# Masks of a first-layer attention: from TensorE products to one VectorE instruction that also takes the row maximum

### What is the reference?

```python
def diff_attention(q, k, v, lam, k_valid):
    ...
        s = jnp.einsum('bqhcd,bkhcd->bhcqk', qb, k).astype(jnp.float32) * scale
        m = causal_mask(qi, idx, k_valid)
        p = jax.nn.softmax(jnp.where(m, s, NEG_INF), axis=-1)
        w = p[:, :, 0] - lam * p[:, :, 1]
        return jnp.einsum('bhqk,bkhe->bqhe', w.astype(v.dtype), v)
...
def mla_attention(qn, qr, kn, kr, v, k_valid):
    ...
        s = (jnp.einsum('bqhd,bkhd->bhqk', qnb, kn)
             + jnp.einsum('bqhr,bkr->bhqk', qrb, kr)).astype(jnp.float32) * scale
        m = causal_mask(qi, idx, k_valid)
        p = jax.nn.softmax(jnp.where(m, s, NEG_INF), axis=-1)
        return jnp.einsum('bhqk,bkhe->bqhe', p.astype(v.dtype), v)
```

### Which lines change?

VectorE's row maximum becomes one instruction that reads the scores in PSUM and the mask in SBUF, writes the negated, scaled and masked scores to e, and reduces them by minimum to the negated maximum. The exponential then works in place on e with scale -1. The mask products on TensorE are gone, and so is the separate scaling of the latent items' maxima. PSUM is released to the next scores by the VectorE instruction and no longer by the exponential; the wait for the free e buffer moves from ScalarE to VectorE.

```diff
@@ scores (TensorE)
-                        pe.wait_ge(exp_done, before + 1)
+                        pe.wait_ge(max_ready, before + 1)
...
                         if it["kind"] == "diff":
-                            pe.matmul(cols, dq[hd][c][:, q0:q0 + nq], dk[hd][:, ks], start=True, stop=True)
+                            mm = pe.matmul(cols, dq[hd][c][:, q0:q0 + nq], dk[hd][:, ks], start=True, stop=True)
                         else:
                             pe.matmul(cols, mqn[hd][:, q0:q0 + nq], mkn[hd][:, ks], start=True, stop=False)
-                            pe.matmul(cols, mqr[hd][:, q0:q0 + nq], kr[0][:, ks], start=False, stop=True)
-                        m0 = P + it["qb"] * T + bank * HALF_T
-                        mm = pe.matmul(cols, ident_bf[:, 0:nq], m_ab[:, m0:m0 + HALF_T], start=False, stop=True,
-                                       skip_group_check=True)
+                            mm = pe.matmul(cols, mqr[hd][:, q0:q0 + nq], kr[0][:, ks], start=False, stop=True)
@@ first_out (TensorE)
-                    pe.wait_ge(exp_done, attention.last_in_pair[t.pair] + 1)
+                    pe.wait_ge(max_ready, attention.last_in_pair[t.pair] + 1)
@@ exponentials (ScalarE)
                 act.wait_ge(max_ready, x + 1)
-                if it["m"] >= 2:
-
-                    act.wait_ge(pt_full, it["m"] - 1)
-                act.activation(as_wide(e_buf[it["m"] % 2][c][0:nq, :]), tiles_ps[pair][0:nq, :, 0:HALF_T], ACT.Exp,
-                               bias=neg_max[0:nq, x:x + 1], scale=MLA_SCALE if it["kind"] == "mla" else 1.0,
+                e = e_buf[it["m"] % 2][c][0:nq, :]
+                act.activation(e, e, ACT.Exp, bias=neg_max[0:nq, x:x + 1], scale=-1.0,
                                accum_out=row_sum[0:nq, x:x + 1]).then_inc(exp_done, 1)
@@ row_maxima (VectorE)
                 dve.wait_ge(scores_full, x + 1)
-                if it["kind"] == "diff":
-
-                    dve.tensor_reduce(neg_max[0:nq, x:x + 1], tiles_ps[pair][0:nq, :, 0:HALF_T], AX.XY, ALU.max,
-                                      negate=True).then_inc(max_ready, 1)
-                    return
-                read = mark(dve.tensor_reduce(row_max[0:nq, x:x + 1], tiles_ps[pair][0:nq, :, 0:HALF_T], AX.XY,
-                                              ALU.max))
-                dve.wait_ge(vec_step, read)
-                dve.tensor_scalar(neg_max[0:nq, x:x + 1], row_max[0:nq, x:x + 1], -MLA_SCALE, None, ALU.mult
-                                  ).then_inc(max_ready, 1)
+                if x == 0:
+
+                    dve.wait_ge(masks_in, 32)
+                if it["m"] >= 2:
+
+                    dve.wait_ge(pt_full, it["m"] - 1)
+                m0 = P + it["qb"] * T
+                dve.tensor_tensor_reduce(as_wide(e_buf[it["m"] % 2][c][0:nq, :]), tiles_ps[pair][0:nq, :, 0:HALF_T],
+                                         m_ab[0:nq, m0:m0 + T].rearrange("p (c n) -> p c n", c=2),
+                                         -MLA_SCALE if it["kind"] == "mla" else -1.0, -MASKED, ALU.add, ALU.min,
+                                         neg_max[0:nq, x:x + 1]).then_inc(max_ready, 1)
```

More of the change, by code:

```diff
@@ L421, in build @@
         N_SETS = sum(len(it["sets"]) for it in items)
-        row_max, neg_max, row_sum, inv_sum = (place(n, [P, N_SETS], F32) for n in
-                                                    ("row_max", "neg_max", "row_sum", "inv_sum"))
+        neg_max, row_sum, inv_sum = (place(n, [P, N_SETS], F32) for n in
+                                                    ("neg_max", "row_sum", "inv_sum"))
         o_sq, o_norm, o_raw = square, pre, [turned[:, i * NEAR:(i + 1) * NEAR] for i in range(2)]
```

### What does the profiler show before the change?

How to read it: one execution, slowest core, us unless ns; L and a number is a source line. 1 busy time by engine, 2 the same in 40 slices (tenths; PEclk the granted TensorE clock), 3 DMA queues, 4 the chain that set the end, 5 groups by cost and what they waited for, 6 DMA issues and landing times.

```text
span 1088.5 us, 18451 instructions; the slowest of 8 cores (1084.5 to 1088.5 us)
## 1 busy us (share of the span) xinstructions
PE 1036.1 (95%) x7470; PEld 988.9 (91%) x7470; DVE 701.0 (64%) x977; ACT 503.0 (46%) x843; POOL 218.6 (20%) x203
## 2 busy tenths in 40 slices
PE   5999999999999999998899999999999999868996
PEld 5999999999999999998577899999999999748973
DVE  5544542244444545657655899977698877767995
ACT  5422331232232223213544666665566665647993
POOL 0000000000001330000011354442344442101980
PEclk9999999999999999999999999999999999988999
DMA  9533433233243213213001977885577875599994
GB/s 251 153 97 91 121 100 78 62 95 97 86 126 100 78 59 97 79 30 97 20 22 57 279 242 216 253 270 173 167 232 222 261 262 164 163 300 267 281 294 146
DMA packets 66291, 168.36 MB, mean 155 GB/s; under 512 B 5152, under 2 KB 31776, under 8 KB 66080
## 3 DMA queue, kind: packets, MB, share of 16 engines
q1 hardware_dynamic: 66208, 167.20, 51.2%
HBM read 166.92 MB, written 0.26 MB: 154 GB/s over the span
## 4 chain that ended last, share of the span: by engine, by line
PE 81%; DVE 9%; issue 5%; DMA 2%; ACT 1%; POOL 1%; SPq 0%; POOLq 0%; DVEq 0%; ACTq 0%
PE tile L558 41%; PE tile L566 21%; PE tile L568 10%; DVE w_lo L1278 5%; PE aux L771 1%; PE tile L930 1%; DMA h<-x_t 1%; DMA raw<-w_gu 1%; PE aux L576 1%; PE tile L739 1%; PE aux L586 1%; PE aux L759 1%; ACT w_hi L996 1%; DVE neg_max L1525 0%; PE aux L690 0%
## 5 line engine op out<-in xcount | busy, mean ns | idle before, releaser
L996 ACT ACTIVATE w_hi<-raw 128x1024 fp32r<-128x1024 f32 (+2 forms) x173 | 183.3, 1062 | 357.1 <-PE tile L558 324.2
L558 PE MATMUL tile<-xg,w_hi 128*128 128x264 f32 x1760 | 289.6, 287 | 11.6 <-DVE xg L1288 10.8
L558 PEld LDWEIGHTS tile<-xg,w_hi 128*128 128x128 f32 x1760 | 245.8, 191 | 12.2 <-issue 11.5
L1278 DVE TENSOR_TENSOR w_lo<-raw,w_hi 128x1024 fp32r<-128x1024 f32 (+2 forms) x173 | 220.2, 1274 | 50.7 <-ACT w_hi L996 47.6
L566 PE MATMUL tile<-xg_near,w_hi 128*128 128x416 f32 x720 | 217.1, 367 | 2.6 <-DVE xg_near L1288 2.6
L568 PE MATMUL tile<-xg_near,w_lo 128*128 128x208 f32 x720 | 186.3, 259 | 0.0
L558 PE MATMUL tile<-xg,w_lo 128*128 128x264 f32 x880 | 178.4, 285 | 0.0
L1278 DVE TENSOR_TENSOR w_lo<-raw_more,w_hi 128x1024 fp32r<-128x1024 f32 (+1 forms) x90 | 125.5, 1400 | 21.6 <-ACT w_hi L996 19.3
L566 PEld LDWEIGHTS tile<-xg_near,w_hi 128*128 128x128 f32 x720 | 135.0, 188 | 3.7 <-DVE xg_near L1288 3.1
L568 PEld LDWEIGHTS tile<-xg_near,w_lo 128*128 128x128 f32 x720 | 137.6, 191 | 0.0
L558 PEld LDWEIGHTS tile<-xg,w_lo 128*128 128x128 f32 x880 | 136.7, 190 | 0.0
(11 more groups left out here) (261 smaller groups left out, 1457.6 us busy)
## 6 DMA issues: line engine op xcount, KB each, us to landing
raw<-w_gu SPq DMA_DIRECT2D x92, 512.0 KB, 4.3
raw_more<-w_gu SPq DMA_DIRECT2D x62, 512.0 KB, 4.8
raw<-w_dn SPq DMA_DIRECT2D x31, 704.0 KB, 5.1
raw_more<-w_dn SPq DMA_DIRECT2D x17, 704.0 KB, 5.9
raw<-w_ab SPq DMA_DIRECT2D x17, 512.0 KB, 3.8
raw<-w_abo SPq DMA_DIRECT2D x8, 512.0 KB, 4.2
w_tails<-w_gu SPq DMA_DIRECT2D x7, 512.0 KB, 7.9
raw_late<-w_gu SPq DMA_DIRECT2D x6, 512.0 KB, 11.3
```

What stands on the lines that cost most here:

```text
L558: mm = pe.matmul(pair[:, bank, 0:HALF_T], wt, x[:, part, bank * HALF_T:(bank + 1) * HALF_T], start=start and n == 0, stop=stop and n == 2)
L996: act.activation(hi, raw, ACT.Copy).then_inc(hi_ready, 1)
L1278: dve.tensor_tensor(lo, raw, hi, ALU.subtract).then_inc(lo_ready, 1)
```

### How fast was the old version?

| What | Value |
|---|---|
| time, median of 3 runs | 1089.39 us (1089.33 to 1090.36) |
| span of the profiled execution, slowest core | 1088.5 us |
| spans of the 8 cores | 1084.5 to 1088.5 us |
| busy over the span: PE, DVE, ACT | 95%, 64%, 46% |
| attention: first scores, last value product | 518.6 us, 589.7 us |
| 518 to 532 us: PE, DVE, ACT busy of 14.0 us | 10.88, 9.34, 7.28 us |
| 532 to 548 us: PE, DVE, ACT busy of 16.0 us | 15.56, 10.52, 8.56 us |
| 548 to 584 us: PE, DVE, ACT busy of 36.0 us | 33.16, 21.92, 17.74 us |
| score products of one bank in the chain (L739 x2) | 0.45 us, the next bank's start 0.56 us after |
| scaling of a row maximum (L1531), 8 times | 0.15 us each |
| granted TensorE clock, 518 to 600 us | 1.00 of full speed |

### What was expected?

The attention was taken as bound first by VectorE and ScalarE, then mostly TensorE, then TensorE waiting for GpSimd; 0.2 - 1.1 - 1.2 = -2.1 us gave 1087.3 us, range 1085.3 to 1090.3.

### Faster or slower?

New time over old: 0.9975, so close to no change.

| | before | after |
|---|---|---|
| time, median of 10 runs each, taken in turns | 1090.26 us (1088.84 to 1091.51) | 1087.76 us (lowest 1085.34) |
| ratio after to before | | 0.9975, 95% interval 0.9965 to 0.9984 |
| span of the profiled execution, slowest core | 1088.5 us | 1083.8 us |
| first scores to the end of the last value product | 73.0 us | 69.5 us |
| TensorE busy over the span | 1036.1 us | 1032.2 us |

The account below looks back on a forecast made before the run.

Parts of the forecast that it names:

- TensorE's mask products: In the attention, 48 mask products removed, each costing TensorE about 0.11 us, 5.3 us in all.
- the sum: Between 518 and 592 us, the attention's three parts added: 0.2 - 1.1 - 1.2 = -2.1 us.
- the latent heads: Four heads of about 8.5 us, TensorE waiting for the GpSimd rstd: -0.3 per head, -1.2 us.
- 0.1 for the shorter maximum: Per latent head, a slightly shorter maximum ahead of the GpSimd rstd was counted as 0.1 us saved.
- The mis-sized term: VectorE's instruction with mask operand, 528 written elements and accumulator read-out: 0.82 us estimated, 0.12 more per set.
- 0.18 us for a beat of two sets: Up to 531.84 us, after four masks gain about 0.3 us, three VectorE and ScalarE beats lose 0.18 each.
- the first part: Up to 531.84 us, where VectorE and ScalarE limit at 3.52 us per beat: net +0.2 us.
- The two differential heads: From 531.84 to 548.27 us, mostly TensorE: six masks off, one longer VectorE instruction, -0.54 per head, -1.1 us.
- The earlier release of PSUM: Claimed worth nothing, since PSUM does not hold the scores after the first beats.
- The rival: New instruction at 1.2 us, VectorE loop 4.5 us a beat, 1095 us; slower by over 0.2% had chance 0.13.

Follow-up runs that it names:

- the second comparison: The changed kernel timed again beside the kernel before, on the chip that also runs the masks four times: 1087.38 against 1089.67 us, ratio 0.9977 (0.9968 to 0.9986).

### Why was the prediction right in the main, and where its terms were off?

The prediction said 1087.3 us, 2.1 us faster than before, and that TensorE's mask products would be the gain. The kernel took 1087.76 against 1090.26 us, ratio 0.9975 (0.9965 to 0.9984). The mechanism held, but that the number came so close is in part luck: the attention, which the sum was made for, gained 3.5 us and not 2.1, by terms that were all off the same way, and the timing is too coarse to tell 2.1 from 3.5.

**The main cause is TensorE's time for the masks.** With the mask products left out and nothing in their place the attention takes 70.2 us instead of 73.0; the changed kernel takes 69.5, and 72.4 with the products put back. So they carry 2.8 to 2.9 of its 3.5 us. That is about half of the 5.3 us that 48 products cost TensorE; the rest was hidden behind VectorE, ScalarE and GpSimd.

**A mask product costs 0.11 us, not the 277 ns of its record.** The prediction read this from the spacing of the banks in the chain of the kernel before:

```profile
532.61 0.45 PE tile L739 x2
533.05 0.11 PE tile L744
533.17 0.45 PE tile L739 x2
```

It holds. With each product done four times, the first item's twelve more delay the first transposes by 1.35 us, 0.11 each. The Trainium skill, page "TensorE: Matmul & The Clock Gate", section "Back-to-back issue gap", gives N/2.4 + 2.5 ns for a product by itself at the high clock, by an estimate 112.5 ns for 264 columns; the trace agrees, at a granted clock of 1.00. The same section of the Trainium skill puts products in a stream with weight loads, as these are, below that formula at large N (about 131 ns at N=512); at 264 columns this trace shows nothing below it, and the measured 0.11 us decides.

**In the latent heads two of four masks are hidden.** The prediction held that TensorE waits there for a chain from the odd item's scores over VectorE to GpSimd, so that the even item's masks save nothing. It holds: without masks a head (from one product that spreads the GpSimd result to the next) is 0.22 us shorter, two products, and with four times the masks half of the addition disappears. A head of the changed kernel is 0.37 us shorter (8.53 to 8.14, 8.46 to 8.10): 0.22 by masks and the rest mostly by the scaling that is gone, which cost 0.18 us per head when it was put back alone. The prediction had 0.3 per head; its 0.1 for the shorter maximum is more than its own prices give, 0.12 us more against 0.15 less.

**The mis-sized term is the new VectorE instruction.** The prediction gave it 0.82 us, 0.12 more per set than the reduction. (Its 0.18 us for a beat of two sets has no working; by its own price it would be 0.24.) It takes 0.70 like the reduction, and its read-out of 0.08 us runs beside the next instruction. VectorE's order of time, before (526 to 530.5 us) and after (524.2 to 532 us):

```profile
526.89 0.70 DVE L1525 TENSOR_REDUCE neg_max<-tile 128x1 f32<-128x528 f32 x1
527.51 0.75 DVE L1553 SCALAR_TENSOR_TENSOR e<-e,inv_sum,e 80x528 f32<-80x528 f32 x1
```

```profile
524.50 0.70 DVE L1524 CUSTOM_DVE_ANT_0 e<-tile,m_ab 128x528 f32<-128x528 f32 x1
525.12 0.08 DVE L1524 DVE_READ_ACCUMULATOR2_ANT neg_max<- 128x1 f32 x1
525.12 0.76 DVE L1548 SCALAR_TENSOR_TENSOR e<-e,inv_sum,e 80x528 f32<-80x528 f32 x1
```

In both the next instruction starts 0.62 us after; VectorE pays nothing for the mask. The beats in which VectorE and ScalarE set the pace grow by 0.06 us (3.51 to 3.57, from one group of transposes to the next), not by 0.18. Of this 0.04 would be the exponential, 736 ns from SBUF against 698 from PSUM, which the prediction had not priced; no run has it alone. So the first part, up to the third group of transposes, lost nothing: it was forecast at +0.2 us and measured -0.27. The two differential heads gave -1.3 (forecast -1.1), the latent heads up to the last GpSimd spread -1.35 (forecast -1.2 for all of them), and the stretch behind them another -0.5 that the sum did not have. Of the last, 0.2 is seen with the masks alone left out, and 0.2 each is lost again with the late release of PSUM or the separate scaling put back.

**The earlier release of PSUM was said to be worth nothing.** The reason given was that after the first beats the scores are not held by it. That step fell: with the release alone put back behind the exponential, the attention is 0.36 us longer, 0.2 in the differential heads and 0.2 where the output products take over the PSUM pairs. The reading was right for the kernel before, where a weight load of the scores waits for the exponential once, 1.0 us; without the mask products the scores come sooner, and with the late release it waits five times, 2.5 us in all, and in the kernel before with the masks left out six times, 2.4 us. The prediction had no term for the output products. The timed ratio of that kernel, 0.9976 (0.9966 to 0.9985), can't be told from the changed one's.

**The parts do not simply add.** Of the 3.5 us, the masks alone give 2.8. The release and the scaling, each put back alone, take 0.36 and 0.72, together 1.1 where 0.7 is left. By an estimate from these, the new form costs 0.4 us elsewhere; 0.18 of it is seen up to the third transposes, where the changed kernel takes 12.93 us and the one with the masks left out 12.75. The rest was not taken apart.

**The rival, an instruction slow enough to make VectorE the limit and the kernel 1095 us, is out** by the 0.70 us.

**What stays open.** The shares above are those of the attention; in the timed kernel they are less clear. The attention is 3.5 us shorter, the timed kernel 2.7 and 2.5 us in two comparisons, each uncertain by 1 us. Each run also gave the spans of all eight cores, and their average scatters less than the slowest core does. By it, over the runs that the ratios use, the second comparison gives 3.2 us (2.7 to 3.6), and the kernel with every mask product four times, whose attention is 10.0 us longer, is 9.5 us longer (9.0 to 10.1). So most of such a change reaches the end. But with the masks left out it is 1.9 us (1.5 to 2.3) of 2.8, and with the scaling apart 1.4 (1.0 to 1.8) of 2.8: about 1 us is lost outside the attention in these two kernels, and no run shows why. In the profiled executions the stretch from the end of the last value product to the first projection of the window attention is 342.1 or 342.2 us on at least half of the cores of every kernel; what follows it varies by several microseconds between cores of one kernel. The granted clock there lies below full: before, it was 0.87 to 0.90 on the eight cores on average between 935 and 985 us.

### What carries over to other kernels?

The record of a pipelined product overstates it (276 ns here for 0.11 us); price it by the spacing of starts in the chain, and then ask for each place whether another engine's chain, here GpSimd's, hides it. A mask added where VectorE already reads the scores for their maximum can cost that engine nothing, as here, so a mask product on a busy TensorE is worth moving even at 0.11 us each. A wait that the trace before doesn't show can appear once the work ahead of it is gone: that the scores were free of the exponential held only as long as the masks delayed them. Where the whole kernel scatters by a microsecond, the length of the changed stage in the trace, equal on eight cores within 0.05 us, tells parts of 0.2 us apart that the timing does not.

### What did the runs show of the hardware?

- A bf16 product of 264 columns took 0.11 us from start to start at full granted clock, while its record is 276 ns long.
- Adding a bf16 mask, writing 528 float32 elements and reducing them by minimum took 700 ns in one VectorE instruction, the reduction alone 699; the 80 ns read-out of the accumulator started at the same time as the next instruction.
- The same exponential of 528 elements took 736 ns in place in SBUF and 698 ns out of PSUM.
- VectorE instructions of 0.70 us follow each other at 0.62 us, so their durations in the profile overlap.
